# First attention's scores copied out negated, merge's splits moved, Fourier squares tile by tile, last scales loaded early

## The chip, the cores and the metric
The kernel runs on one core of one Trainium2 chip (trn2). Each time is device microseconds of that core from one launch; three timed executions of the kernel before were taken, and one more was profiled. The engines are TensorE (PE; its weight loads stand apart as PEld), VectorE (DVE), ScalarE (ACT), GpSimd (POOL) and SyncE (SP), which issues the transfers here. Each engine works through its own queue in order and waits on semaphores.

## What is computed
512 latent tokens of width 1024 and 256 context tokens pass through a first block of two layers (differential attention in the first, a Fourier mixer in the second, a SwiGLU before and after each) and a second block (three sparse attention branches and a sliding window, gated and merged, then a mixture of 32 experts). The parts that the change touches, in the reference:

```python
def diff_attn_core(q, k, v, lam):
    s = jnp.einsum('bqhcd,bkhcd->bhcqk', q.astype(jnp.float32), k.astype(jnp.float32))
    p = jax.nn.softmax(s * (1.0 / math.sqrt(HEAD_DIM)), axis=-1)
    a = p[:, :, 0] - lam * p[:, :, 1]
    return jnp.einsum('bhqk,bkhe->bqhe', a.astype(v.dtype), v)

def fourier_mix(h, w_f):
    ...
    f = jnp.fft.fft2(hg, axes=(1, 3), norm="ortho").real
    return f.reshape(b, n, d).astype(h.dtype) @ w_f

mix = (gate_a * (o_a @ w_a[l]) + gate_b * (o_b @ w_b[l])) @ w_o[l]
x = x + mix
```

## The kernel before
The kernel is one long program of stages, each a block in which every engine's queue is written out by hand; the engines meet at the end of a block. Semaphores inside a block name how far another engine must be. Large matrix products run on float32 split into a high and a low part, three matmuls for one product; the splits are made by ACT (high, a copy that rounds) and DVE or POOL (low, the difference).

**First attention (lines 1311 to 1550).** 8 heads (hd) with 4 tiles of 128 queries each give 32 tiles u. For tile u and both columns c of differential attention, PE writes scores of 128 queries against 768 keys into `sc`, the first four PSUM banks, one set for all tiles (line 1336; a 512 and a 256 wide matmul per column, each seen as two instructions). DVE takes the negated maximum of each column into `top` (line 1500). ACT reads the scores from PSUM and writes exponentials into `pr[u % 2]` with their sum in `total` (line 1448). DVE forms the weight of the second column (lines 1506 and 1508) and the difference of the columns in place (line 1511). PE turns the difference in six transposes into `tp` (line 1346), ACT copies that to `aT` (line 1428), and for the head before, PE multiplies with the values (line 1355: in three of four tiles, two key blocks each), whose output DVE copies out (line 1479) and ACT squares (line 1435); from the third head on PE sums those squares (line 1362). PE's queue is: scores(0), then for each u scores(u+1), turn(u), a part of the values product. DVE's is: for each u the two maxima, in the last tile of a head the output copy, then the weight and difference. Scores(u) wait until the exponentials of u-1 are done.

**Fourier mixer (lines 1565 to 1779).** Its tail multiplies by `w_f`: PE makes eight output tiles m of 5.4 us each, DVE adds each to the residual `xy` (`residual`, line 1744), ACT squares the tile (`square_tile`, line 254) and DVE adds the square to `square_sum` (`add_square`, line 259). There is one square buffer, so square m waits for the addition of square m-1. The additions stand from residual 4 on, four tiles behind, and the rest behind the last residual. `keep_busy` (line 278) lets PE run matmuls on the identity behind its last product. The next stage begins with PE summing the squares (lines 269 and 272).

**Second block's scales.** `second_gains` (line 1553) is a block of its own between the last feed-forward and `mixer_inputs`: SP loads `gains2` and waits for it, and the others wait for the block to end.

**Branches and merge (lines 2098 to 2690).** In `branches` 16 units u (4 groups t of heads times 4 query tiles) go through scores (PE), bias with maximum (`tensor_tensor_reduce`, line 2251, DVE), exponentials (ACT), weights (DVE), scaling (POOL, line 2221), transposes (PE, line 2168), copies out of PSUM by ACT (line 2328) and DVE (line 2277), value products (PE, line 2187) and the output copy (ACT, line 2306). Between them stand the preparations of the merge: ACT makes the high parts of the outputs of a finished group t (`output_high`, line 2313) at units 4, 8, 12 and after the last, and the high part of the first weight slab at unit 2 (`slab_high`, line 2089); POOL makes that slab's low part in four quarters (units 5 to 8, line 2094) and the outputs' low parts (`output_low`, line 2211). The merge's first matmul needs the slab and the low parts of three of the four groups; the fourth is needed within its first output tile.

Of the kernel before, what the change touches and what calls it, by code (L numbers as in the profile page):

```python
# [14 lines left out]
P = 128  # L15
# [72 lines left out]
def build(nc, io, ctx):  # L88
# [826 lines left out]
    def first_mixer(nxt):  # L915
# [402 lines left out]
        with nc.Block() as block:  # L1318
# [9 lines left out]
            def _(pe):  # L1328
                def scores(u):
                    hd, q = u // QT, u % QT  # L1330
                    if u > 0:
                        pe.wait_ge(fm["exp"].sem, 2 * u)
# [89 lines left out]
            def _(scalar):  # L1422
# [20 lines left out]
                for u in range(tiles):  # L1443
                    if u >= 2:
                        scalar.wait_ge(fm["turned"].sem, u - 1)
                    for c in range(2):
                        scalar.wait_ge(fm["top"].sem, 2 * u + c + 1)
                        scalar.activation(pr[u % 2][:, c, :], sc[:, c, 0:NT], ACT.Exp, bias=top[:, u % 2, c:c + 1],
# [27 lines left out]
            def _(vector):  # L1476
# [17 lines left out]
                for u in range(tiles):  # L1494
                    for c in range(2):
                        vector.wait_ge(fm["scores"].sem, 2 * u + c + 1)

                        if u >= 2:
                            vector.wait_ge(fm["exp"].sem, 2 * (u - 2) + c + 1)
                        vector.reduce_max(top[:, u % 2, c:c + 1], sc[:, c, 0:NT], AX_X, negate=True)\  # L1500
                            .then_inc(fm["top"].sem, 1)
# [51 lines left out]
    def second_gains():  # L1553
        t0 = tables.at
        with nc.Block() as block:
            @block.sync
            def _(sync):
                sync.dma_start(gains2[:], io["gains2"]).then_inc(tables.sem, 16)
                sync.wait_ge(tables.sem, t0 + 16)
        tables.at += 16  # L1560


    feature_table = ring.buf[:, 2, 0:D]

    def fourier_mixer(nxt):
# [21 lines left out]
        with nc.Block() as block:  # L1587
            @block.sync
            def _(sync):
                sync.dma_start(cn, io["dft_token"].rearrange("p c t n -> p (c t) n")).then_inc(tables.sem, 16)  # L1590
# [65 lines left out]
            def _(scalar):  # L1656
# [29 lines left out]
                scalar.wait_ge(tables.sem, t0 + 16)  # L1686
# [8 lines left out]
                for n in range(1, 4):  # L1695
                    w_split(n)
                for m in range(KD):
                    if m == KD - 1:
                        scalar.activation(warm[:, 0:1], eps[:], ACT.Sqrt)
# [16 lines left out]
            def _(vector):  # L1716
# [50 lines left out]
                for m in range(2, KD):  # L1767
                    residual(m)
                    if m >= 4:
                        add_square(vector, m - 4, NX)  # L1770
                for m in range(4, KD - 1):
                    add_square(vector, m, NX)
# [3 lines left out]
        tables.at += 16  # L1776
# [314 lines left out]
    def slab_low(eng, i, w_high, w_low, h0, cols=slice(0, SLOT)):  # L2091
        s = i % 2
        eng.wait_ge(fm["wo_high"].sem, h0 + i + 1)
        eng.tensor_tensor(w_low[s][:, cols], ring.buf[:, s, cols], w_high[s][:, cols].bitcast(F32), ALU.subtract)\
            .then_inc(fm["wo_low"].sem, 1)

    def branches(block, F, V2, kcT, vc, Oab, O_high, O_low, w_high, w_low):
# [109 lines left out]
        def _(gpsimd):  # L2207
            def output_low(t):
                for i, k in enumerate((t, t + TT)):
                    gpsimd.wait_ge(in_high.sem, g0 + 2 * t + i + 1)  # L2210
# [943 lines left out]
```

## Time and profile before

| what | us |
|---|---|
| median of the runs | 3219.08 |
| lowest and highest run | 3218.24, 3228.68 |
| the profiled execution's time | 3211.04 |
| its span in the trace | 3208.9 |
| PE busy | 3009.8 (94%) |
| DVE busy | 1419.1 (44%) |
| ACT busy | 902.6 (28%) |
| POOL busy | 274.2 (9%) |
| mean granted clock of PE | 0.971 of full |

Busy shares are averages over stages with different limits. The first attention's tiles lie between 874 and 1032 us of the span, the Fourier stage's tail before 1986, the scales' block at 2359 to 2361, the branches' end and the merge's start around 2732. In a row of the timeline the first number is the start, the second the length of what is merged into the row (xN instructions, overlapping), and the bracket the idle time ahead of it and who ended it. The granted clock stands between 0.5 (1.2 GHz) and 1.0 (2.4 GHz).

### The profile page before, as it was taken

The page shows a single profiled execution, that of the slowest core. Times are in us where ns is not written, and L with a number is a line of the kernel's source. Part 1 is how long each engine was busy: PE and PEld are TensorE (multiplying, and loading weights), DVE is VectorE, ACT ScalarE, POOL GpSimd, SP SyncE. Part 2 cuts the span into 40 slices and gives each one's busy share as a digit, 9 for nine tenths or more (in the row PEclk, how much of TensorE's full clock was granted, in tenths as well). Part 3 has the DMA queues.
Part 4 walks back from the last instruction along what each step waited for, and adds up shares of the span by engine and source line. Part 5 has one row for each costly group of instructions (what it writes and reads, how often), then busy time and mean ns, then how long its engine had stood idle before and what let it go on. Part 6 is the DMA issues. An engine that isn't in the chain of part 4 may idle for free. (4 is left out here: it accounts for less than half of the span.)

```text
span 3208.9 us, 38033 instructions
## 1 busy us (share of the span) xinstructions
PE 3009.8 (94%) x15018; PEld 2318.0 (72%) x15018; DVE 1419.1 (44%) x2210; ACT 902.6 (28%) x1422; POOL 274.2 (9%) x290
## 2 busy tenths in 40 slices
PE   6999999899988999999999999999999988989995
PEld 4888888777733677888888887888878765764442
DVE  3646463545566465564333343333332267521112
ACT  3211121232255222223222232222233255321111
POOL 1000000001100100001000011000010155012221
PEclk9999999999989899999999999999999989989998
DMA  5323333221000165453222212223232200438895
GB/s 230 131 97 120 106 114 126 70 85 53 27 1 1 66 240 219 164 211 110 92 93 104 80 51 74 97 83 105 84 112 92 111 27 1 165 125 339 357 369 203
DMA packets 78061, 395.79 MB, mean 123 GB/s; under 512 B 17520, under 2 KB 19952, under 8 KB 51312
## 3 DMA queue, kind: packets, MB, share of 16 engines
q1 hardware_dynamic: 66416, 385.65, 32.6%
q0 software_dynamic: 11520, 8.43, 0.8%
q8 instruction: 84, 1.38, 0.2%
q14 instruction: 41, 0.34, 0.0%
HBM read 444.34 MB, written 16.78 MB: 144 GB/s over the span
## 5 line engine op out<-in xcount | busy, mean ns | idle before, releaser
L676 PE MATMUL ps<-h_high_ffn,weights_high_ffn 128*128 128x512 f32 (+1 forms) x1696 | 624.3, 368 | 8.3 <-DVE weights_low_ffn L811 4.1
L677 PE MATMUL ps<-h_low_ffn,weights_high_ffn 128*128 128x512 f32 (+1 forms) x1696 | 623.5, 368 | 0.0
L678 PE MATMUL ps<-h_high_ffn,weights_low_ffn 128*128 128x512 f32 (+1 forms) x1696 | 623.2, 367 | 0.0
L676 PEld LDWEIGHTS ps<-h_high_ffn,weights_high_ffn 128*128 128x128 f32 x1696 | 320.2, 189 | 63.7 <-issue 9.5
L678 PEld LDWEIGHTS ps<-h_high_ffn,weights_low_ffn 128*128 128x128 f32 x1696 | 320.1, 189 | 52.9
L677 PEld LDWEIGHTS ps<-h_low_ffn,weights_high_ffn 128*128 128x128 f32 x1696 | 320.3, 189 | 52.5
L676 PE MATMUL ps<-hidden_high_ffn,weights_high_ffn 128*128 128x512 f32 (+1 forms) x880 | 328.1, 373 | 17.7 <-DVE weights_low_ffn L811 10.4
L760 ACT ACTIVATE weights_high_ffn<-weights 128x2048 fp32r<-128x2048 f32 (+4 forms) x160 | 244.0, 1525 | 346.2 <-PE ps L678 275.5
L811 DVE TENSOR_TENSOR weights_low_ffn<-weights,weights_high_ffn 128x2048 fp32r<-128x2048 f32 (+4 forms) x160 | 289.6, 1810 | 84.2 <-ACT weights_high_ffn L760 82.7
L677 PE MATMUL ps<-hidden_low_ffn,weights_high_ffn 128*128 128x512 f32 (+1 forms) x880 | 326.6, 371 | 0.0
L678 PE MATMUL ps<-hidden_high_ffn,weights_low_ffn 128*128 128x512 f32 (+1 forms) x880 | 326.4, 371 | 0.0
L820 DVE TENSOR_TENSOR tmp<-ps,tmp 128x512 f32<-128x512 f32 x110 | 68.2, 636 | 429.7 <-ACT tmp L770 429.7
L770 ACT ACTIVATE tmp<-ps 128x512 f32<-128x512 f32 x110 | 58.7, 555 | 656.9 <-PE ps L678 653.1
L676 PEld LDWEIGHTS ps<-hidden_high_ffn,weights_high_ffn 128*128 128x128 f32 x880 | 167.6, 190 | 48.7 <-issue 10.3
L835 DVE SCALAR_TENSOR_TENSOR xy<-ps,mods,xy 128x512 f32 (+1 forms) x112 | 72.6, 672 | 261.5 <-PE ps L678 261.1
L678 PEld LDWEIGHTS ps<-hidden_high_ffn,weights_low_ffn 128*128 128x128 f32 x880 | 167.4, 190 | 28.5
L677 PEld LDWEIGHTS ps<-hidden_low_ffn,weights_high_ffn 128*128 128x128 f32 x880 | 167.6, 190 | 28.2
L2811 PE MATMUL ps<-big,work 128*64 128x512 f32 x768 | 169.6, 592 | 1.7 <-DVE work L2877 0.9
L373 DVE CUSTOM_DVE_ANT_0 scratch_ffn<-scratch_ffn 128x1024 f32<-128x1024 f32 x127 | 151.4, 1221 | 1.0 <-DMA scratch_ffn<-in_w_mod 1.0
L2811 PEld LDWEIGHTS ps<-big,work 128*64 128x64 f32 x768 | 65.9, 137 | 100.7 <-issue 100.4
L254 ACT ACTIVATE tmp<-xy 128x512 f32<-128x512 f32 (+3 forms) x64 | 43.9, 686 | 235.6 <-DVE xy L835 149.9
L320 POOL TENSOR_TENSOR weights_low_ffn<-weights,weights_high_ffn 128x512 fp32r<-128x512 f32 x32 | 43.0, 1361 | 779.8 <-ACT weights_high_ffn L311 779.7
(439 smaller groups left out, 4578.3 us busy)
## 6 DMA issues: line engine op xcount, KB each, us to landing
weights<-in_ffn_gu SPq DMA_DIRECT2D x88, 1024.0 KB, 4.9
big<-in_w_exp_gu SPq DMA_DIRECT2D x32, 2048.0 KB, 9.4
scratch_ffn<-in_w_mod SPq DMA_DIRECT2D x35, 1536.0 KB, 6.6
weights<-in_ffn_d SPq DMA_DIRECT2D x24, 768.0 KB, 4.2
weights<-in_w_in SPq DMA_DIRECT2D x16, 1024.0 KB, 4.8
weights<-in_ffn_d SPq DMA_DIRECT2D x24, 640.0 KB, 3.9
weights<-in_w_exp_dn SPq DMA_DIRECT2D x15, 1024.0 KB
hbuf<-in_w_exp_dn SPq DMA_DIRECT2D x12, 1024.0 KB
```

The source lines that it names most:

```text
L254: scalar.activation(last_square[:, 0:cols], x, ACT.Square).then_inc(nm["squared"].sem, 1)
L320: gpsimd.tensor_tensor(quarter(w_low[:, s, :], c), quarter(ring.buf[:, s, :], c), quarter(w_high[:, s, :], c).bitcast(F32), ALU.subtract). ...
L373: vector.tensor_tensor_reduce(mod_w[b][:, j, :] if last else mod_product, mod_w[b][:, j, :], cond_row[:, c, :], 1.0, 0.0, ALU.mult, ALU.ad ...
L676: pe.matmul(out, wh, xh, start=(k == 0), stop=False)
L677: pe.matmul(out, wh, xl, start=False, stop=False)
L678: mm = pe.matmul(out, wl, xh, start=False, stop=(k == n - 1))
L760: scalar.activation(w_high[:, s, 0:n], ring.buf[:, s, 0:n], ACT.Copy).then_inc(high_done[s].sem, 1)
L770: scalar.activation(tmp[:, s, a:a + n], gate_up(s, 0, c), ACT.Silu).then_inc(silu_g[s].sem, 1)
L811: vector.tensor_tensor(w_low[:, s, 0:n], ring.buf[:, s, 0:n], w_high[:, s, 0:n].bitcast(F32), ALU.subtract).then_inc(ring.used[s], 1)
L820: vector.tensor_tensor(tmp[:, s, a:a + n], gate_up(s, 1, c), tmp[:, s, a:a + n], ALU.mult)\
L835: vector.scalar_tensor_tensor(x, down(s, c), g, x, ALU.mult, ALU.add)\
L2811: mm = pe.matmul(ps[b * CAP:(b + 1) * CAP, 2 + n % 2, :], gT[:, k, b * CAP:(b + 1) * CAP], w[:, k, :], start=(k == 0), stop=(k == KD - 1))
```

## The change
Four edits.

1. First attention. DVE's maximum is replaced by one `tensor_tensor_reduce` per column (`negated`) that reads the scores from PSUM, adds a column of zeros, multiplies by -1, writes the result into `pr[u % 2]` and keeps its minimum in `top`. ACT's exponentials then work in place on `pr` with scale -1. Scores(u) wait for `top` of u-1 instead of its exponentials. On DVE negated(u+1) stands ahead of the difference of u, and it waits for the turn that freed `pr` (a wait that ACT had before). PE's queue keeps its order.
2. Fourier tail. On DVE each addition of a square stands behind the next residual; ACT's third weight split stands behind the first square.
3. The load of `gains2` is issued by SP at the start of the Fourier stage, ahead of the token table, whose reader waits for both; the block of its own goes.
4. Merge's preparations. POOL has none of them. ACT makes group 0's high parts at unit 13, the slab's at unit 14, groups 1 and 2 behind its copies of unit 15. DVE makes group 0's low parts at unit 13, the whole slab's at unit 14, and groups 1 to 3 behind its last copy.

```diff
                 def scores(u):
                     hd, q = u // QT, u % QT
                     if u > 0:
-                        pe.wait_ge(fm["exp"].sem, 2 * u)
+                        pe.wait_ge(fm["top"].sem, 2 * u)
...
                 for u in range(tiles):
-                    if u >= 2:
-                        scalar.wait_ge(fm["turned"].sem, u - 1)
                     for c in range(2):
                         scalar.wait_ge(fm["top"].sem, 2 * u + c + 1)
-                        scalar.activation(pr[u % 2][:, c, :], sc[:, c, 0:NT], ACT.Exp, bias=top[:, u % 2, c:c + 1],
+                        scalar.activation(pr[u % 2][:, c, :], pr[u % 2][:, c, :], ACT.Exp, bias=top[:, u % 2, c:c + 1], scale=-1.0,
...
-                for u in range(tiles):
+
+                def negated(u):
                     for c in range(2):
                         vector.wait_ge(fm["scores"].sem, 2 * u + c + 1)
-
                         if u >= 2:
                             vector.wait_ge(fm["exp"].sem, 2 * (u - 2) + c + 1)
-                        vector.reduce_max(top[:, u % 2, c:c + 1], sc[:, c, 0:NT], AX_X, negate=True)\
-                            .then_inc(fm["top"].sem, 1)
+                            vector.wait_ge(fm["turned"].sem, u - 1)
+                        vector.tensor_tensor_reduce(pr[u % 2][:, c, :], sc[:, c, 0:NT], column[:, 0:1].to_broadcast([P, NT]), -1.0, 3e38,
+                                                    ALU.add, ALU.min, top[:, u % 2, c:c + 1]).then_inc(fm["top"].sem, 1)
+
+                vector.wait_ge(fm["column"].sem, 2)
+                negated(0)
+                for u in range(tiles):
+                    if u + 1 < tiles:
+                        negated(u + 1)
                     if u >= QT and u % QT == 3:
                         output(u // QT - 1)
                     vector.wait_ge(fm["exp"].sem, 2 * u + 2)
...
-                sync.dma_start(gains2[:], io["gains2"]).then_inc(tables.sem, 16)
-                sync.wait_ge(tables.sem, t0 + 16)
...
         with nc.Block() as block:
             @block.sync
             def _(sync):
+                sync.dma_start(gains2[:], io["gains2"]).then_inc(tables.sem, 16)
                 sync.dma_start(cn, io["dft_token"].rearrange("p c t n -> p (c t) n")).then_inc(tables.sem, 16)
...
-                for n in range(1, 4):
-                    w_split(n)
+                w_split(1)
+                w_split(2)
                 for m in range(KD):
+                    if m == 1:
+                        w_split(3)
...
                 for m in range(2, KD):
                     residual(m)
-                    if m >= 4:
-                        add_square(vector, m - 4, NX)
-                for m in range(4, KD - 1):
-                    add_square(vector, m, NX)
+                    for i in (0, 1) if m == 2 else (m - 1,):
+                        add_square(vector, i, NX)
...
                 if u in (3, 7):
                     make_alibi(gpsimd, F, u // TT + 2)
-                if 5 <= u < 9:
-                    slab_low(gpsimd, 0, w_high, w_low, h0, slice((u - 5) * SLOT // 4, (u - 4) * SLOT // 4))
-                if u % TT == 1 and u > TT:
-                    output_low(u // TT - 1)
-            output_low(TT - 1)
...
                 copy(of_unit[u][4:])
+                if u == UNITS - 3:
+                    output_low(0)
+                if u == UNITS - 2:
+                    slab_low(vector, 0, w_high, w_low, h0)
+            for t in range(1, TT):
+                output_low(t)
...
-                if u % TT == 0 and u > 0:
-                    output_high(u // TT - 1)
-                if u == 2:
-                    slab_high(scalar, 0, w_high, h0, n0)
...
                 if u + 2 < UNITS:
                     exponentials(u + 2)
+                if u == UNITS - 3:
+                    output_high(0)
+                if u == UNITS - 2:
+                    slab_high(scalar, 0, w_high, h0, n0)
+            for t in range(1, TT - 1):
+                output_high(t)
             output(UNITS - 1)
             output_high(TT - 1)
```

## Rows read from the trace of the kernel before

**Rows 1.** The page: granted clock of PE in 40 slices of the span, tenths.
```profile
PEclk9999999999989899999999999999999989989998
```

**Rows 2.** One line's instructions, maxima and differences: count, min/median/max ns, first and last start.
```profile
L1500 DVE TENSOR_REDUCE top<-ps x64: 947/951/959, 874.4 to 1028.5; 128x1 f32<-128x768 f32 x64
...
L1511 DVE SCALAR_TENSOR_TENSOR first_prob<-first_prob,total x32: 1017/1019/1021, 877.8 to 1031.2; 128x768 f32<-128x768 f32 x32
```

**Rows 3.** Timeline of one attention tile: start, us, engine line operation, idle before.
```profile
905.11 1.02 DVE L1511 SCALAR_TENSOR_TENSOR first_prob<-first_prob,total 128x768 f32<-128x768 f32 x1
...
906.18 0.87 PE L1346 MATMUL ps<-ident,first_prob 128*128 128x128 f32 x6
906.26 1.82 DVE L1500 TENSOR_REDUCE top<-ps 128x1 f32<-128x768 f32 x2
...
906.89 1.88 PE L1355 MATMUL ps<-first_turned,V 128*128 128x512 f32 x4
...
909.52 0.16 DVE L1506 RECIPROCAL total<-total 128x1 f32<-128x1 f32 x1 [1.43 <-ACT first_prob L1448]
...
909.54 1.56 PE L1336 MATMUL ps<-K,Q 64*128 64x512 f32 x8 [0.77 <-ACT first_prob L1448]
...
909.98 1.02 DVE L1511 SCALAR_TENSOR_TENSOR first_prob<-first_prob,total 128x768 f32<-128x768 f32 x1
```

**Rows 4.** One line's instructions on PE, values product and turn: min/median/max ns.
```profile
L1355 PE MATMUL ps<-first_turned,V x96: 592/592/1062, 902.3 to 1038.9; 128*128 128x512 f32 x96
...
L1346 PE MATMUL ps<-ident,first_prob x192: 272/273/477, 879.2 to 1032.9; 128*128 128x128 f32 x192
```

**Rows 5.** Timeline, the first scores and the first maxima.
```profile
872.83 1.56 PE L1336 MATMUL ps<-K,Q 64*128 64x512 f32 x8 [2.86 <-PEq L992]
...
874.40 1.82 DVE L1500 TENSOR_REDUCE top<-ps 128x1 f32<-128x768 f32 x2 [1.33 <-PE ps L1336]
```

**Rows 6.** One line's instructions: `tensor_tensor_reduce` with 1024 elements, min/median/max ns.
```profile
L373 DVE CUSTOM_DVE_ANT_0 scratch_ffn<-scratch_ffn x127: 1217/1221/1225, 82.8 to 1438.2; 128x1024 f32<-128x1024 f32 x127
```

**Rows 7.** Timeline of DVE in the branches: the same instruction with 512 elements.
```profile
2705.28 0.68 DVE L2251 CUSTOM_DVE_ANT_0 work<-ps,hbuf 128x512 f32<-128x512 f32 x1
```

**Rows 8.** Lines view, 880 to 1035 us: busy, mean ns, idle before.
```profile
L1479 DVE COPY first_out<-ps 128x512 f32<-128x512 f32 x7 | 4.8, 692 | 5.0 <-PE ps L1355 5.0
```

**Rows 9.** Windows view, first head: engines' busy us, granted clock, DMA share, GB/s.
```profile
877.00:902.40 25.40, 17.33 (x71) 9.42 (x72) 17.12 (x25) 12.37 (x23) 0.00 (x0) 0.73 0.00 1
```

**Rows 10.** Timeline of PE in the first head, a turn and the scores.
```profile
879.24 1.54 PE L1346 MATMUL ps<-ident,first_prob 128*128 128x128 f32 x6
...
882.25 2.93 PE L1336 MATMUL ps<-K,Q 64*128 64x512 f32 x8 [1.47 <-ACT first_prob L1448]
```

**Rows 11.** Lines view of PE, 877 to 902.4 us.
```profile
L1336 PE MATMUL ps<-K,Q 64*128 64x512 f32 x20 | 7.6, 847 | 10.7 <-ACT first_prob L1448 10.7
L1346 PE MATMUL ps<-ident,first_prob 128*128 128x128 f32 x30 | 6.3, 366 | 0.0
```

**Rows 12.** Timeline at the end of the Fourier stage.
```profile
1979.33 0.75 DVE L1744 SCALAR_TENSOR_TENSOR xy<-ps,mods,xy 128x512 f32<-128x512 f32 x1 [4.10 <-PE ps L1601]
...
1985.12 0.63 ACT L254 ACTIVATE tmp<-xy 128x512 f32<-128x512 f32 x1 [0.73 <-DVE tmp L259]
...
1986.06 1.84 PE L269 MATMUL ps<-ones,tmp 128*128 128x1 f32 x8 [4.76 <-PEq L1587]
```

**Rows 13.** Timeline of PE at two other borders: ahead of Fourier stage, behind the scales.
```profile
1862.01 1.02 PE L269 MATMUL ps<-ones,tmp 128*128 128x1 f32 x8 [0.30 <-PEq L619]
...
2361.42 1.02 PE L269 MATMUL ps<-ones,tmp 128*128 128x1 f32 x8 [2.39 <-PEq L1555]
```

**Rows 14.** Timeline in the branches and at the merge's start.
```profile
2700.18 1.15 ACT L2313 ACTIVATE branch_out_high<-hbuf 128x512 fp32r<-128x512 f32 x2
...
2731.29 0.42 DVE L2277 COPY weights<-ps 128x256 f32<-128x256 f32 x1 [0.98 <-PE ps L2168]
...
2732.80 0.50 PE L2608 MATMUL ps<-branch_out_high,merge_w_high 128*128 128x512 f32 x1 [0.49 <-ACT hbuf L2306]
```

More of the change, by code:

```diff
@@ L1551, in first_mixer @@
             fm[name].at += n
[L1553 to L1557, printed above, removed]
-                sync.dma_start(gains2[:], io["gains2"]).then_inc(tables.sem, 16)
-                sync.wait_ge(tables.sem, t0 + 16)
-        tables.at += 16
     feature_table = ring.buf[:, 2, 0:D]
@@ L1685, in _ @@
                     input_high(k)
-                scalar.wait_ge(tables.sem, t0 + 16)
+                scalar.wait_ge(tables.sem, t0 + 32)
                 for i in range(4, units):
@@ L1775, in fourier_mixer @@
         squares_taken()
-        tables.at += 16
+        tables.at += 32
         for c, n in zip(names, (KD, KD, KD, 5, 5, units + KD, units + KD, units + KD, 4, 4, KD, KD)):
@@ L2089, in slab_high, with slab_low @@
         scalar.activation(w_high[s], ring.buf[:, s, :], ACT.Copy).then_inc(fm["wo_high"].sem, 1)
-    def slab_low(eng, i, w_high, w_low, h0, cols=slice(0, SLOT)):
+    def slab_low(eng, i, w_high, w_low, h0):
         s = i % 2
         eng.wait_ge(fm["wo_high"].sem, h0 + i + 1)
-        eng.tensor_tensor(w_low[s][:, cols], ring.buf[:, s, cols], w_high[s][:, cols].bitcast(F32), ALU.subtract)\
+        eng.tensor_tensor(w_low[s], ring.buf[:, s, :], w_high[s].bitcast(F32), ALU.subtract)\
             .then_inc(fm["wo_low"].sem, 1)
@@ L2207, in _ @@
         def _(gpsimd):
-            def output_low(t):
-                for i, k in enumerate((t, t + TT)):
-                    gpsimd.wait_ge(in_high.sem, g0 + 2 * t + i + 1)
-                    gpsimd.tensor_tensor(O_low[:, k, :], Oab[:, k, :], O_high[:, k, :].bitcast(F32), ALU.subtract)\
-                        .then_inc(in_low.sem, 1)
             make_alibi(gpsimd, F, 1)
@@ L2278, in copy, with output_low @@
                                        ps[:, 6 + c % 2, 0:2 * P * len(chunks[c][1])]).then_inc(bm["copied_vec"].sem, 1)
+            def output_low(t):
+                for i, k in enumerate((t, t + TT)):
+                    vector.wait_ge(in_high.sem, g0 + 2 * t + i + 1)
+                    vector.tensor_tensor(O_low[:, k, :], Oab[:, k, :], O_high[:, k, :].bitcast(F32), ALU.subtract)\
+                        .then_inc(in_low.sem, 1)
             bias(0)
@@ L2614, in _ @@
                     if m % 2 == 0:
-                        pe.wait_ge(fm["wo_low"].sem, l0 + 4 + m // 2)
+                        pe.wait_ge(fm["wo_low"].sem, l0 + 1 + m // 2)
                     if m >= 4:
@@ L2624, in _ @@
                     if m % 2 == 0:
-                        pe.wait_ge(fm["wo_low"].sem, l0 + 8 + m // 2)
+                        pe.wait_ge(fm["wo_low"].sem, l0 + 5 + m // 2)
                     if m >= 4:
@@ L2984, in build @@
     own = stage_buffers("_2", ("big",))
-    second_gains()
     F = big[:, 0:16 * NX].rearrange("p (k n) -> p k n", k=16)
```

## The prediction

> **What bounds the kernel now.** I read the page first: TensorE (PE) carries most of the span and its granted clock is full in nearly every slice [rows 1]. Averages settle little here, since three of the four edits lie at stage borders and the fourth in the one stretch where PE alternates with others: the 32 query tiles of the first attention. Its length comes from the lines view: first maximum at 874.4, last difference at 1031.2 us, so 156.8 us, or 4.9 a tile [rows 2].
>
> The order of time inside one tile shows what sets that 4.9 [rows 3]. The two maxima (1.82) follow the previous difference at once, the exponentials of both columns follow, and the reciprocal starts 1.43 after the maxima ended; then 0.46 to the difference (1.02), then the next maxima. PE lies beside this: the transposes of the previous tile at 906.18 and the values product at 906.89 run while VectorE (DVE) takes the maxima, and the next scores at 909.54 run while DVE takes reciprocal and difference. So PE's queue and DVE's queue overlap almost entirely.
>
> **Part 1, attention: who waits for what.** PE's queue is unchanged: scores(u+1), turn(u), values product, scores(u+2), turn(u+1). Scores(u+1) now wait for the copy of tile u and not for its exponentials, which is the intent. But DVE's queue changes too: it becomes negated(u+1), then the difference of u. Negated(u+1) needs scores(u+1). Scores(u+1) stand on PE behind turn(u-1) and the values product. Turn(u-1) needs difference(u-1). So: difference(u-1), turn(u-1), values product, scores(u+1), negated(u+1), difference(u), turn(u): a ring of one tile in which every step of PE and every large step of DVE stands once, none beside another. Before, the ring over PE spanned two tiles. Queued behind the waiting negated(u+1) on DVE are the copy of a head's output and difference(u); behind turn(u) on PE are the values product and the next scores.
>
> The ring at full clock, step by step:
> - difference's end to turn: 905.11 + 1.02 = 906.13 to 906.18, 0.05; turn to the next PE work 0.71 (906.18 to 906.89) [rows 3];
> - values product, in 3 of 4 tiles: four matmuls, 1.88 in all with the last taking 0.592 [rows 3, 4], so (1.88 - 0.592)/3 = 0.43 apart, 4 x 0.43 = 1.72;
> - scores' start to DVE's start on them: 872.83 to 874.40, 1.57 [rows 5];
> - negated: the trace has this instruction with 1024 elements at 1.22 and, from PSUM, with 512 at 0.68 [rows 6, 7]; 768 lie halfway, 0.95 each, 1.90 for two. A second operand that repeats one element is shown nowhere: I bound the instruction by 0.92 (three quarters of 1.22) and 1.22 (as dear as 1024), and take 0.95, which is also what the maxima take (0.951) [rows 2];
> - a wait already met 0.1, 0.46 to the difference (909.52 to 909.98), difference 1.02 [rows 3].
> Sum without values product 0.05 + 0.71 + 1.57 + 1.90 + 0.1 + 0.46 + 1.02 = 5.81; with it 7.53. The exponentials, which now read what DVE copied, cost nothing: the two run beside PE's 2.3 to 4 us, even if reading there cost a third more, so the 1.43 of waiting goes, and what is late next is the scores.
>
> Between the first and the last difference there are 31 steps, the last of which needs no scores. 30 x 5.81 = 174.3; 20 values products x 1.72 = 34.4; 6 output copies in the ring x 0.69 [rows 8] = 4.1; 6 out_sums of two such matmuls, 0.86 each, = 5.2: 218.0. Ahead of the first difference: negated(0) 1.90 + 0.1, scores(1) 1.57, negated(1) 1.90, 0.56 = 6.0. The last step: 1.02 + 0.69 + 0.56 = 2.3. Together 226.3 against 156.8: **+69.5** at full clock. The bounds of the new instruction move this by -2 or +16.
>
> **The clock.** In this ring PE stands still during DVE's part, 1.90 + 0.1 + 0.46 + 1.02 and the 0.05 behind it, some 3.5 us in each tile, where [rows 3] shows it still for well under 1. The nearest stretch is the first head, 877 to 902 us, which has no values products: PE waits 10.7 us for ACT in its five tiles [rows 11], some 2 us a tile, and the granted clock averages 0.73, that is, it goes to and fro between 2.4 and 1.2 GHz [rows 9]. What the low level costs: scores of one tile 2.93 against 1.56 [rows 5, 10], 1.37; a turn 1.54 against 0.87 [rows 3, 10], 0.67; a values product another 1.72; an out_sums 0.86. If all ran low: 30 x (1.37 + 0.67) + 34.4 + 5.2 = 100.8. What share runs low: in that stretch the 512-column scores took 847 ns on average, between 592 at full and 1062 at low level [rows 4, 11] (this pair is that of the values product, of the same columns), 54%; the transposes 366 between 273 and 477 [rows 4, 11], 46%. I take the upper, 0.55, since the idle pieces get longer: **+55**, bounds 0 and 101.
>
> **Part 2, Fourier tail.** The last residual starts at 1979.33; additions and squares then alternate until the last square at 1985.12, and PE starts the next stage at 1986.06 [rows 12]. Between lie the residual's 0.7, four additions and three squares: 5.1, some 1.45 for an addition with its square. With each addition behind the next residual only the last pair remains and three go, 3 x 1.45 = 4.35: **-4.35**. PE's filling matmuls behind the last product end at 1981.3 (4.76 idle before 1986.06), just before the border would come (1981.7), so that the whole of it counts. PE then doesn't fall to the low level either: the two sums' first took 1.84 here and 1.02 at the like border of 1862 [rows 12, 13], twice 0.8: -1.6 (bounds 0 and -2). ScalarE's (ACT) third split stands behind one square now; it waits there for its load anyway, PE wants it three slabs later, and it costs nothing. Sum **-6.0**.
>
> **Part 3, scales.** PE waits 2.4 us for the block with the load, until 2361.42; at the border without one they start 0.3 behind PE's last matmul [rows 13]: **-2.1**. The load moves ahead of the token table on SyncE's queue, one issue of some 0.3 us; no view of waits names that table, whose first reader is ACT behind four products, and uncovered it would be +0.3.
>
> **Part 4, merge.** Off ACT: two splits (1.15) at three places where a copy for PE queues behind them [rows 14], and one slab, from GpSimd (POOL) the slab's quarters and the low parts. If ACT was late at all three, 3 x 1.15 = 3.5; if the slab and POOL were late too, up to twice that; nothing if others were. Added: one pair at the third last unit, +1.15 in front of the next copy; and at the end DVE must make the low parts of two pairs behind its last copy (2731.29 + 0.42 = 2731.7, then four of some 0.6 each, an estimate from the 0.68 of [rows 7], = 2734.2), while PE began the merge at 2732.80 [rows 14]: +1.5. Sum 2.65 - 3.5 - 1 (a little of the slab's and POOL's) = **-2**, bounds +3 and -6. The last pair's low part and slab stay hidden behind the merge's first matmuls.
>
> **Sum.** The profiled execution took 3211.04. +69.5 + 55 - 6.0 - 2.1 - 2 = +114.4: 3325. The median of the runs shown is 8.0 above that execution (3219.08), so 3333 on that scale; I say 3334.
>
> **Rivals.**
> (a) The copy frees the banks early and scores run ahead of the turn, as the edit means; the ring is then DVE's own work, 1.90 + 0.1 + 0.46 + 1.02 + 0.69/4 = 3.65 a tile, 117 against 157 us, and with the borders' 10: 3219 - 50 = 3169, **faster**. It decides if scores(u+1) get past turn(u-1) and the values product on PE. Against it: the program's order, and that in [rows 3] PE never does so. 3%. On this the Trainium skill ("TensorE: Matmul & The Clock Gate", "Step-by-step: what each phase is for") says that only weight loads are pulled ahead and matmuls stay in program order. By that rule a few tenths of a weight load per tile could go, and rival (a) could not happen.
> (b) The low level holds through the whole loop, as each tile starts behind an idle piece: +100.8 for the clock, 3379. For it: idle pieces 3.5 us long against some 2 in the first head. Against it: the head's scores are already low only half the time, and values products lengthen each busy piece. 10%. The same page ("HAM oscillation — how this bites in real kernels") tells of a kernel whose every tile started cold behind its wait; that rule gives this rival.
> (c) The clock stays full, because the values products fill PE for 4 us at a time: 3279. Against it: the 0.73 of [rows 9] with shorter idle pieces. 7%.
> (d) The loop is serial but a step hides that I count, such as the scores' tail; within 0.3%, only if 115 us were wrong. 2%.
>
> **How the numbers follow.** Forecast 78%, (a) 3%, (b) 10%, (c) 7%, (d) 2%. The range 3290 to 3382 runs from about a quarter of the clock's cost to all of it, and takes in the new instruction's bounds (+16) and the merge's. A measurement of this kernel tells about 0.3% (10 us) from none: faster 3%, same 2%, slower 95%.
>
> **What would show it.** The trace of after should have the first loop at some 280 us; maxima gone, in their place pairs near 0.95 each; DVE waiting for PE's scores before each pair, 2.3 to 4 us; PE waiting for the difference before each turn, over 3 us; exponentials waited for by nobody; granted clock between 0.6 and 0.85 there. Borders near 0.3 us of PE idle after the Fourier stage and the last feed-forward. Wrong if scores start before the previous turn, or if the new instruction takes 1.5 us.

## The result and the profile after

| what | before | after |
|---|---|---|
| median of the runs, us | 3218.66 | 3311.66 |
| lowest and highest run, us | 3214.24, 3228.68 | 3304.02, 3315.73 |
| the profiled execution's time, us | 3211.04 | 3304.02 |
| its span, us | 3208.9 | 3302.2 |

After over before is 1.0282, with a 95% interval of 1.0251 to 1.0312: 93 us slower in the medians and 93.3 in the spans. The page of the kernel after, its span, engines and the 40 slices (PE's busy tenths, then its granted clock):

```profile
span 3302.2 us, 38053 instructions
...
PE 3033.8 (92%) x15018; PEld 2321.7 (70%) x15018; DVE 1421.1 (43%) x2283; ACT 907.2 (27%) x1422; POOL 261.8 (8%) x278
...
PE   6999999899756699999999999999999988989995
...
PEclk8999999999878889999999999999999999999998
```

PE is busy 0.5 to 0.7 in four slices in a row, 826 to 1156 us (a slice is 82.6), and the clock stands at 0.7 to 0.8 in them, where before it had 0.8 or more [rows 1]. Stage borders show where time was added or saved. The first instruction of a stage on PE starts this much later than before: behind the first attention 113.6 us (1109.37 to 1223.01), ahead of the Fourier stage 113.7, behind it 109.6 (1986.06 to 2095.66), behind the block with the scales 105.4 (2361.42 to 2466.80), at the branches' first scores 104.2, at the merge's first matmul 94.7 (2732.80 to 2827.53), at the end 93.3. So the first attention costs 113.6 and three smaller gains give 20 back.

**First attention.** One line's instructions, the new one and the difference (count, min/median/max ns, first and last start):

```profile
L1499 DVE CUSTOM_DVE_ANT_0 first_prob<-ps,column x64: 951/956/959, 875.9 to 1135.2; 128x768 f32<-128x768 f32 x64
...
L1516 DVE SCALAR_TENSOR_TENSOR first_prob<-first_prob,total x32: 1017/1019/1020, 881.6 to 1142.4; 128x768 f32<-128x768 f32 x32
```

From the first to the last difference 260.8 us against 153.4 before [rows 2]. Waits of the kernel after, 880 to 1138 us (total us, times, longest):

```profile
DVE first_prob L1499 <- PE ps L1336: 153.9, 31, 6.8
...
ACT first_prob L1446 <- DVE top L1499: 118.6, 31, 6.0
PE ps L1346 <- DVE first_prob L1516: 106.3, 31, 3.9
```

DVE waits 153.9 us for PE's scores and PE 106.3 for DVE's difference, each once a tile, and nobody waits for the exponentials. The timeline shows the ring closed (weight loads and ACT left out). The scores at 906.34 and the turn at 912.58 run at the low clock, the scores at 917.26 and the turn at 922.13 at the full one; a values product stands between the difference at 911.51 and the next:

```profile
906.34 2.93 PE L1336 MATMUL ps<-K,Q 64*128 64x512 f32 x8
...
909.30 0.96 DVE L1499 CUSTOM_DVE_ANT_0 first_prob<-ps,column 128x768 f32<-128x768 f32 x1 [4.49 <-PE ps L1336]
...
910.18 0.95 DVE L1499 CUSTOM_DVE_ANT_0 first_prob<-ps,column 128x768 f32<-128x768 f32 x1
...
911.06 0.16 DVE L1511 RECIPROCAL total<-total 128x1 f32<-128x1 f32 x1
...
911.51 1.02 DVE L1516 SCALAR_TENSOR_TENSOR first_prob<-first_prob,total 128x768 f32<-128x768 f32 x1
...
912.58 1.54 PE L1346 MATMUL ps<-ident,first_prob 128*128 128x128 f32 x6 [3.31 <-DVE first_prob L1516]
...
913.91 3.41 PE L1355 MATMUL ps<-first_turned,V 128*128 128x512 f32 x4
...
917.26 1.56 PE L1336 MATMUL ps<-K,Q 64*128 64x512 f32 x8
...
918.85 0.96 DVE L1499 CUSTOM_DVE_ANT_0 first_prob<-ps,column 128x768 f32<-128x768 f32 x1 [6.32 <-PE ps L1336]
...
922.13 0.88 PE L1346 MATMUL ps<-ident,first_prob 128*128 128x128 f32 x6 [3.31 <-DVE first_prob L1516]
```

No step of PE lies beside a large step of DVE any more, unlike in [rows 3]. PE stands still for 3.31 us ahead of each of these turns. The windows view (busy us of PE, weight loads, DVE, ACT, POOL, then granted clock) of the loop before, then of the loop after, and of two pieces of it, without and with values products:

```profile
874.00:1032.00 158.00, 127.52 (x534) 61.82 (x530) 109.09 (x168) 86.66 (x166) 0.00 (x0) 0.91 0.00 1
...
876.00:1138.00 262.00, 153.85 (x524) 72.02 (x525) 105.44 (x228) 91.52 (x165) 0.00 (x0) 0.81 0.00 0
...
876.00:909.00 33.00, 17.90 (x64) 9.75 (x64) 16.61 (x33) 14.77 (x25) 0.00 (x0) 0.71 0.00 1
...
1014.00:1049.00 35.00, 20.45 (x70) 9.62 (x70) 13.86 (x34) 12.25 (x24) 0.00 (x0) 0.85 0.00 1
```

**The borders and the merge.** Timeline of the kernel after: end of the Fourier stage, start of the stage behind the last feed-forward, start of the merge.

```profile
2092.97 0.75 DVE L1742 SCALAR_TENSOR_TENSOR xy<-ps,mods,xy 128x512 f32<-128x512 f32 x1 [4.10 <-PE ps L1597]
2093.64 0.68 DVE L259 TENSOR_TENSOR tmp<-tmp 128x512 f32<-128x512 f32 x1
...
2095.66 1.02 PE L269 MATMUL ps<-ones,tmp 128*128 128x1 f32 x8 [0.72 <-PEq L1582]
...
2466.80 1.02 PE L269 MATMUL ps<-ones,tmp 128*128 128x1 f32 x8 [0.30 <-PEq L619]
...
2824.89 3.69 DVE L2268 TENSOR_TENSOR branch_out_low<-hbuf,branch_out_high 128x512 fp32r<-128x512 f32 x6
...
2827.53 0.47 PE L2607 MATMUL ps<-branch_out_high,merge_w_high 128*128 128x512 f32 x1 [2.06 <-DVE branch_out_low L2268]
```

From the last residual to PE's next stage 2.69 us against 6.73 [rows 12]; behind the scales PE stands still for 0.30 instead of 2.39 [rows 13]; at the merge it waits 2.06 for DVE's low parts, where it had waited 0.49 [rows 14].

### The profile page after: what moved, and what is told of

Its sections match the earlier page's. It is cut to its first block and busy times, and to the rows that moved or that the text cites. A ratio compares the mean times of both kernels' runs of the same rounds, so it can differ in the third digit from the quotient of the medians.

```text
span 3302.2 us, 38053 instructions
## 1 busy us (share of the span) xinstructions
PE 3033.8 (92%) x15018; PEld 2321.7 (70%) x15018; DVE 1421.1 (43%) x2283; ACT 907.2 (27%) x1422; POOL 261.8 (8%) x278
## 5 line engine op out<-in xcount | busy, mean ns | idle before, releaser
L676 PEld LDWEIGHTS ps<-hidden_high_ffn,weights_high_ffn 128*128 128x128 f32 x880 | 167.7, 191 | 50.7 <-DVE weights_low_ffn L811 11.6
L1346 PE MATMUL ps<-ident,first_prob 128*128 128x128 f32 x192 | 37.8, 350 | 108.5 <-DVE first_prob L1516 108.5
L1499 DVE CUSTOM_DVE_ANT_0 first_prob<-ps,column 128x768 f32<-128x768 f32 x64 | 58.8, 955 | 156.7 <-PE ps L1336 156.7
```

The costliest lines, as they stand in the source:

```text
L676: pe.matmul(out, wh, xh, start=(k == 0), stop=False)
L1346: mm = pe.transpose(tp[:, m * P:(m + 1) * P], pr[u % 2][:, 0, m * P:(m + 1) * P], ident[:])
L1499: vector.tensor_tensor_reduce(pr[u % 2][:, c, :], sc[:, c, 0:NT], column[:, 0:1].to_broadcast([P, NT]), -1.0, 3e38, ALU.add, ALU.min, top[ ...
```

## Experiments

The theory throughout is that of the prediction: DVE's new order, against PE's kept one, makes a serial ring. Ratios are to the kernel before on the same chip, with 95% intervals.

**Which part carries the loss.** `e1_attention_only` is before with edit 1 alone; `e2_without_attention` is before with edits 2 to 4.

> The kernel before with the attention's part of the change alone. Serial-ring theory: the first loop grows as in the changed kernel (first pass over scores to last difference 266 us against 157), all else stays, so about +113 us on before, ratio 1.035. Rival, that the borders and the merge carry part of the loss: clearly under +100. Rival, that the other three edits give nothing: the same time as the changed kernel, +93.

> The changed kernel with the attention as before; the Fourier tail, the scales' load and the merge's preparations as changed. If the three gain what the two traces show (Fourier tail and the clock behind it 6.2, scales 2 to 3, branches and merge 8), 17 to 20 us less than before, ratio 0.994. By my prediction's terms: 10 less, 0.997. Rival, that the shift behind them is chance: no difference.

Measured: e1 3326.74 us, 1.0345 (1.0296 to 1.0394), +109; e2 3194.41 us, 0.9932 (0.9910 to 0.9953), which is -22 by the ratio. The differences of e1 run from 878.4 to 1141.1 us, 262.7. The first attention carries the whole loss. The other three edits gain twice what their 10 us in the prediction said; below they are taken apart.

**Undo DVE's order alone.** `e3_dve_order_back` keeps the new instruction, the exponentials in place and the earlier release of PE, and only puts negated(u) back directly ahead of the difference of u:

```diff
-                negated(0)
                 for u in range(tiles):
-                    if u + 1 < tiles:
-                        negated(u + 1)
+                    negated(u)
```

> The changed kernel with one thing undone: on DVE negated(u) stands directly ahead of the difference of u, as the maxima did before; the copy into pr, the new wait of the scores and all else stay. If DVE's order closes the ring: the loop falls from 266 us to that of before or a little less (first to last difference 150 to 155 us), time as before less the 20 us of the other three edits. Rival, that the copy with its waits is dear wherever it stands: the loop stays over 200 us.

Measured: 3188.49 us, 0.9919 (0.9895 to 0.9944); by the ratios, 0.9919 against 1.0282, 117 us below the kernel after. Difference line, then two waits of this kernel (882 to 1027 us), and the windows view of its loop:

```profile
L1514 DVE SCALAR_TENSOR_TENSOR first_prob<-first_prob,total x32: 1017/1019/1019, 882.3 to 1026.6; 128x768 f32<-128x768 f32 x32
```

```profile
DVE total L1509 <- ACT first_prob L1446: 27.2, 24, 1.1
...
PE ps L1346 <- DVE first_prob L1514: 15.9, 24, 1.0
```

```profile
882.00:1027.00 145.00, 117.28 (x526) 56.15 (x522) 105.44 (x227) 86.65 (x162) 0.00 (x0) 0.98 0.00 1
```

First to last difference 144.3 us, less than the 153.4 of before and than the 150 to 155 expected: one call put back turns the loss into a gain. DVE waits again for exponentials, 1.1 us a tile (1.43 in [rows 3]), but PE waits for the difference only 15.9 us, and the clock is 0.98 where before has 0.91. How the 9 us below before divide between the clock and the earlier scores was not told apart. So neither the instruction nor the in-place exponentials nor PE's earlier release costs anything; the order on DVE does.

**The clock by itself.** `e4_pe_filled` is the kernel after with ten matmuls on the identity ahead of each turn, whose result nothing reads, so that PE does not stand still. They wait for ACT's copy of the last turn.

```diff
                         scores(u + 1)
+                    if u > 0:
+                        pe.wait_ge(fm["turned_copied"].sem, u)
+                    for _ in range(10):
+                        pe.matmul(ps[:, 5, 2 * P:3 * P], ident[:], ident[:], start=True, stop=True)
                     turn(u)
```

> The changed kernel with ten identity matmuls (some 2.4 us at full clock) on PE ahead of each turn, in time in which PE waits for DVE's difference; they compute nothing that is used. If the clock carries the part of the loss that goes beyond the ring at full clock: granted clock near 1.0 in the loop, loop about 219 us against 266, so 40 to 48 us less than the changed kernel, still some 45 more than before. Rival, that clock is not what costs: same time as the changed kernel, or longer by what the fillers push out.

Measured: 3268.00 us, 1.0167 (1.0137 to 1.0196). The difference line and the windows view of this kernel:

```profile
L1520 DVE SCALAR_TENSOR_TENSOR first_prob<-first_prob,total x32: 1017/1019/1020, 881.1 to 1100.0; 128x768 f32<-128x768 f32 x32
```

```profile
876.00:1100.00 224.00, 191.68 (x1162) 128.46 (x1163) 105.91 (x232) 92.21 (x166) 0.00 (x0) 1.00 0.00 1
```

The clock is full in the whole loop and the loop is 218.9 us instead of 260.8. The added matmuls are not in the way: PE still stands still behind them until DVE's difference is there, as this turn shows (31 such waits in the loop):

```profile
912.30 0.88 PE L1346 MATMUL ps<-ident,first_prob 128*128 128x128 f32 x6 [0.89 <-DVE first_prob L1520]
```

The difference between the two loops is 41.9 us for the clock; the ratios, 1.0282 and 1.0167, put the whole kernel 37 us lower, and their intervals leave some 14 us either way. The ring itself is untouched: DVE still waits 111.5 us for scores (880 to 1100 us), and 50 us of loss against before (3217.83) stay, though the other three edits give some 20 back. The ring at full clock thus costs some 70.

**Keep DVE's order and turn PE's too.** `e5_scores_ahead` lets PE make scores of u+2 ahead of turn(u):

```diff
                 scores(0)
+                scores(1)
                 for u in range(tiles):
-                    if u + 1 < tiles:
-                        scores(u + 1)
+                    if u + 2 < tiles:
+                        scores(u + 2)
                     turn(u)
```

> The changed kernel with PE's queue turned round: scores(u+2) stand ahead of turn(u). If the place of the scores on PE is the cause: PE and DVE overlap again; the ring is difference, turn 0.9, negated 1.8, difference 1.5, 4.2 to 4.4 a tile, loop 135 to 145 us, so 120 to 130 less than the changed kernel and 30 to 40 less than before, ratio to before 0.989. Rival, that the copy itself or its two new waits on DVE cost the time: the loop stays over 200 us.

Measured: 3203.14 us, 0.9964 (0.9938 to 0.9989); first to last difference 158.1 us (886.1 to 1044.2), clock 0.90. The loss is gone, as it must be if the ring was the cause, but the loop is longer than expected. One wait of this kernel (884 to 1045 us), then its timeline:

```profile
DVE first_prob L1500 <- PE ps L1346: 50.8, 29, 2.9
```

```profile
915.08 1.02 DVE L1517 SCALAR_TENSOR_TENSOR first_prob<-first_prob,total 128x768 f32<-128x768 f32 x1
...
916.26 0.87 PE L1346 MATMUL ps<-ident,first_prob 128*128 128x128 f32 x6
...
917.31 0.96 DVE L1500 CUSTOM_DVE_ANT_0 first_prob<-ps,column 128x768 f32<-128x768 f32 x1 [1.21 <-PE ps L1346]
```

With two `pr` buffers negated(u+2) can start only when turn(u) has read the first, so DVE waits 1.2 us for the turn, and more while the clock is low. The next difference starts at 919.52, so this step, at full clock, is 4.44 us.

**One buffer more.** `e8_three_buffers` is e5 with a third `pr` buffer, in memory that is free at this stage, so that negated(u+2) no longer waits for turn(u):

```diff
-        pr = [placed(f"first_prob{b}", (120 + 6 * b) * K1, [P, 2, NT]) for b in range(2)]
+        pr = [placed(f"first_prob{b}", (120 + 6 * b) * K1, [P, 2, NT]) for b in range(2)] + [placed("first_prob2", 24 * K1, [P, 2, NT])]
...
-                        if u >= 2:
+                        if u >= 3:
                             vector.wait_ge(fm["exp"].sem, 2 * (u - 2) + c + 1)
-                            vector.wait_ge(fm["turned"].sem, u - 1)
+                            vector.wait_ge(fm["turned"].sem, u - 2)
```

> Scores ahead of the turn on PE as in the run before it, and a third buffer for pr, so that negated(u+1) no longer waits for turn(u-1). In the run before, DVE waited 1.2 us in each tile of 4.44 for that turn. If that wait is what is left at full clock: 3.7 to 4.0 a tile there, loop 130 to 145 us against 158. Rival, that PE's own queue at a low clock is the limit by then: the loop stays near 155 us.

Measured: 3179.53 us, 0.9886 (0.9863 to 0.9909). First to last difference 132.0 us (886.0 to 1018.0). One wait of this kernel and its windows row:

```profile
DVE first_prob L1500 <- PE ps L1336: 23.4, 24, 3.0
```

```profile
884.00:1018.00 134.00, 115.57 (x522) 55.76 (x522) 104.42 (x228) 86.85 (x162) 0.00 (x0) 0.97 0.00 1
```

This is the fastest of all and beats both kernels: 1.1% below before and by the ratios 127 us below after. Here DVE is busy 104 of 134 us. The 117 us that rival (a) gave DVE's own work are not reached. From the third head on the steps are 3.14, 3.49, 4.01 and 6.34 us (the last head's final one 4.86), and in the long one DVE waits for PE twice, for scores and then for the values product whose output it copies:

```profile
930.95 0.96 DVE L1500 CUSTOM_DVE_ANT_0 first_prob<-ps,column 128x768 f32<-128x768 f32 x1 [1.74 <-PE ps L1336]
...
933.48 0.69 DVE L1478 COPY first_out<-ps 128x512 f32<-128x512 f32 x1 [0.69 <-PE ps L1355]
```

**Filling where PE is the supplier.** `e9_three_buffers_filled` is e8 with five identity matmuls, unread, behind each turn that has no values product:

```diff
                     turn(u)
+                    if not (u >= QT and u % QT < 3) and u + 3 < tiles:
+                        pe.wait_ge(fm["turned_copied"].sem, u + 1)
+                        for _ in range(5):
+                            pe.matmul(ps[:, 5, 2 * P:3 * P], ident[:], ident[:], start=True, stop=True)
```

> The same with five identity matmuls (1.2 us, not used) behind each turn that no values product follows, where PE idles some 2 us. If the clock's falls behind those pieces cost the rest: granted clock near 1.0 in the loop, 5 to 15 us less than the run with three buffers alone, loop 120 to 130 us. Rival: the fillers delay the scores behind them by as much as the clock gives.

Measured: 3190.30 us, 0.9914 (0.9888 to 0.9940), 11 us above e8. The windows row of its loop:

```profile
881.00:1021.00 140.00, 125.85 (x622) 66.61 (x622) 102.71 (x225) 86.25 (x162) 0.00 (x0) 1.00 0.00 1
```

The clock is full, yet the loop is 139.7 us instead of 132.0: the added matmuls and their wait for ACT stand in front of scores that DVE wants. From the third head on the step of 3.49 us in e8 is 4.82 here, six times, which is the whole 8 us, and the others are as in e8, so the full clock gives nothing there. The same trick that gave 42 us in e4 costs 8 here. Where the other 3 us lie is not told apart: in its profile the branches' clock was 0.81 against 0.89 in e8, by chance or not, and their stretch 156.1 us against 145.1.

**The small edits.** `e10_borders_only` is before with edits 2 and 3, `e6_merge_only` before with edit 4.

> The kernel before with the Fourier tail's edit and the scales' load alone. By the two traces: Fourier tail 4.1 and the low clock behind it about 2, scales 2.1 and what follows 1: 8 to 10 us less than before, ratio 0.997. By my prediction's terms: 8.1. Rival, that the border is hidden by something else later: no difference.

> The kernel before with the merge's edit alone (high parts on ACT and low parts on DVE both moved as in the change). In the profiles so far the stretch from the branches' first scores to the merge's first matmul took 152.7 and 163.6 us with before's order at granted clocks of 0.89 and 0.79, and 143.2, 144.2, 151.1 and 156 us with the new order at 0.93, 0.91, 0.83 and 0.81. If the edit itself gives 6 us at a like clock, as these suggest, 5 to 9 us less than before, ratio 0.998. By my prediction's term: 2 less, not to be told from before. Rival, that only the chance of the clock differs: no difference.

Measured, 12 runs each against 23 of before: e10 3207.50 us, 0.9964 (0.9946 to 0.9981), by the ratio -11.6; e6 3212.33 us, 0.9970 (0.9953 to 0.9988), by the ratio -9.7, with an interval of -15 to -4. Together -21, as e2. In e10 the Fourier stage is 120.39 us between its two borders (1865.17 to 1985.56) against 124.05, and the stretch behind it up to the next border 370.24 against 375.36. Of those 5.1 us 2.1 are the scales' idle time; some 2.4 of the other 3 stand right behind the Fourier border, where each of the two sums took 1.02 us instead of 1.84 and a group of eight matmuls behind them 1.1 instead of 1.9.

**Where the merge's edit gains.** Its surplus over the predicted 2 us was not explained, so `e7_lows_on_dve` moves only the low parts off POOL to DVE and leaves ACT's splits where they were; one profiled run.

> The kernel before with, of the merge's preparations, only the low parts moved from POOL to DVE as in the change; ACT makes the high parts where it did before. From the first score matmul of the branches to the merge's first matmul: 152.7 us before, 143.2 in the changed kernel. If POOL's load was what held the units back, 143 to 146 here; if ACT's high parts ahead of its copies were, as my prediction had it, 150 or more.

Measured: 3207.26 us in one run, beside 3212.59 for before on that chip; from the branches' first scores to the merge 145.8 us against 152.7. The two stretches ran at different clocks, 0.92 here and 0.89 before:

```profile
2581.90:2727.70 145.80, 120.76 (x976) 81.17 (x976) 117.30 (x448) 88.15 (x331) 78.04 (x120) 0.92 0.04 15
```

An estimate for the old order at 0.92, by a line through before and e1 (163.6 at 0.79), is 149.4. So the low parts alone give some 3.6 us; e10, with the old order too, lies 3 us under that line (150.7 at 0.88), so this estimate is rough. A row of PE in the lines view of that stretch tells how long the value products waited for a copy by ACT or by DVE; the kernel before, e7, and e6:

```profile
L2187 PE MATMUL ps<-weights,rope 128*64 128x128 f32 x416 | 38.0, 306 | 23.6 <-ACT weights L2328 13.1 <-DVE weights L2277 10.4
```

```profile
L2187 PE MATMUL ps<-weights,rope 128*64 128x128 f32 x416 | 37.2, 300 | 17.5 <-ACT weights L2329 12.3 <-DVE weights L2266 5.0
```

```profile
L2187 PE MATMUL ps<-weights,rope 128*64 128x128 f32 x416 | 39.2, 312 | 14.3 <-ACT weights L2325 8.0 <-DVE weights L2266 6.1
```

In the three profiles with the old order (before, e1, e10) PE waits for ACT 13.1, 10.8, 11.4 and for DVE 10.4, 9.0, 8.8; in the eight with the new one (after, e2, e3, e4, e5, e6, e8, e9) 7.8 to 8.8 and 5.0 to 6.8. The means fall by 3.5 us each. e7, with ACT as before, loses only DVE's part. So of PE's waiting ACT's splits cost 3.5 and POOL's low parts another 3.5, and the second comes through DVE. A likely way, from the timeline of the kernel before, DVE and POOL alone:

```profile
2656.56 1.83 POOL L2077 TENSOR_TENSOR hbuf<-tmp,slopes 128x512 f32<-128x512 f32 x2
...
2657.66 0.76 DVE L2264 TENSOR_SCALAR stat<-stat 128x8 f32<-128x8 f32 x1
...
2659.02 1.55 DVE L2269 TENSOR_SCALAR work<-work,stat 128x31 f32<-128x31 f32 x2
2659.27 1.26 POOL L2094 TENSOR_TENSOR merge_w_low<-weights,merge_w_high 128x512 fp32r<-128x512 f32 x1
...
2660.49 2.19 POOL L2221 TENSOR_TENSOR work<-work,stat 128x128 f32<-128x128 f32 x6
```

An operation of DVE on eight elements takes 0.76 us and ends (2658.42) when POOL's ends (2658.39); that work of POOL the edit leaves where it is. The pair on 31 elements ends at 2660.57, when POOL's quarter of the slab ends at 2660.53. It is the same with POOL's low parts of the outputs: an operation of DVE on two elements (line 2256) runs 1.18 us to 2639.62, and POOL's pair (line 2211) ends at 2639.60. The quarter also stands on POOL in front of the scaling at 2660.49; but PE's own waiting for the scaling is no shorter without it (2.2 us before, 3.6 in e7). The same small group in the lines view, before and then e7 (count, busy us, mean ns, idle before):

```profile
L2255 DVE TENSOR_SCALAR stat<-stat 128x8 f32<-128x8 f32 x16 | 7.9, 493 | 0.6
```

```profile
L2244 DVE TENSOR_SCALAR stat<-stat 128x8 f32<-128x8 f32 x16 | 6.0, 378 | 0.5
```

That POOL holds DVE up is read from these rows; no run shows that the 3.5 us come by it, and most of the stretching stays in e7. The Trainium skill ("SBUF — State Buffer", "SBUF: two separate sides") says that POOL and DVE share a pair of memory ports, which whoever starts first holds for its whole instruction, where DVE's instruction runs in a mode with two ports or, against one of POOL that reads SBUF, has two inputs there. The rows agree with that as far as they go: DVE's end is POOL's end, within 0.04 us three times. No row shows the mode in which DVE ran.

## Why the prediction was right, and where its sizes were off

**Who waits for what in the first attention: right.** The ring of one tile, difference, turn, values product, scores, negated, difference, is what the timeline after shows. e1, e3 and e5 bear it out from three sides: the edit alone carries the loss, taking away DVE's order removes it, and turning PE's queue to match removes it as well. The instruction took 0.956 us where I had 0.95, between its bounds. PE's matmuls never ran past the turn, so rival (a) did not happen; e8 shows that its condition was PE's order, which the edit left as it was. DVE's waits were longer than the 2.3 to 4 us that I said to look for (153.9 over 31 is 5.0): at full clock, in e4, they are 2.45 without and 4.17 with a values product, and 5.13 with the sum of squares as well.

**The length at full clock: right within 2 us, with single terms off both ways.** e4 runs the same ring at full clock and has 224.6 us from the first negated copy (875.39) to the last difference, against my 226.3. The term for DVE's pair and its wait was too long: the second of the pair starts 0.88 behind the first, not 0.95, and the reciprocal 0.88 behind that, so 1.76 instead of 2.0. PE's side was too short by nearly half of that: the scores start 0.80 behind a turn where I had 0.71 (927.69 to 928.50 in e4). A step is 5.68 us without and 7.40 with a values product against my 5.81 and 7.53, some 4 us in the loop. The last step made up for most of it, 4.75 us where I had 2.3: it needs no scores, but its output copy waits for the turn and the values product, and I had put that wait at nothing. So part of the closeness is luck.

**The clock: 42 us, not 55.** The step that failed is the share at the low level, 0.55, taken from the first head. It was the right place to look for the kind of effect and the wrong one for its size, since it has no values products: the piece of after without them has 0.71, near the 0.73 of [rows 9], the next piece 0.74 and the later ones 0.81 to 0.85. Step by step against e4, the ten steps of after without a values product are 1.2 to 2.0 us longer, where 2.04 would be all low, and the twenty with one 0 to 2.2 us longer, where 3.76 would be; six of those twenty lose nothing. What I had argued against rival (b), that values products lengthen PE's busy pieces, would count against my own share too. 42 of my 100.8 is 0.42. The range's lower end, 3290, was 11 us above rival (c), a tenth of the 100.8 and not a quarter. Rival (b) needed every tile low and rival (c) none; the 0.81 of the loop speaks against both. On the page "TensorE: Matmul & The Clock Gate" ("HAM oscillation — how this bites in real kernels") of the Trainium skill each tile of the kernel told of there starts cold behind its wait; by the timeline after some of ours did (the turn at 912.58 took 1.54 us) and others did not (0.88 at 922.13).

**Fourier tail: right.** Between the borders -4.1 in the kernel after and -3.7 in e10, where I had -4.35; PE stood still 0.72 and 0.41 us instead of 0.3. The clock behind the border gave 2.1 in the kernel after and some 3 in e10, where I had 1.6. Together about 6.2 and 6.7 against 6.0.

**Scales: right.** Idle 2.39 to 0.30, -2.1; SP's earlier issue of the load shows nowhere.

**Merge: the sum of -2 was too small.** By the ratio of e6 it is -9.7, between -15 and -4. At the same granted clock it looks smaller: at 0.89 the stretch from first scores to merge is 152.7 us with the old order and 145.1 with the new one (e4, e8), at 0.88 it is 150.7 (e10) with the old, and by a line between e5 (151.2 at 0.86) and e8 about 147 with the new. e6's own profile has 151.5 at 0.85, where the rough line through before and e1 gives 157 for the old order. So 4 to 8 us, an estimate. ACT's term for the three places was 3.5, and PE's waiting for ACT fell by 3.5; the low parts' +1.5 at the merge's start was right (2.06 - 0.49 = 1.6). The step that failed is "a little of the slab's and POOL's" at 1: PE's waiting for DVE's copies fell by 3.5 when the quarters and low parts left POOL, as e7 shows; that they had stood in DVE's way is what the rows above suggest. The last 1.15 that I had added for the split at the third last unit is within ACT's net 3.5 and did not show on its own.

**The sum.** Predicted +114.4: 124.5 for the attention, -6.0, -2.1, -2. Measured in the spans +93.3: +113.6 for the attention, -4.1 and -2.1 of clock, -2.1 (and 1.2 in the stages behind), -9.5 from the branches to the merge's start, -1.4 behind it. The attention's length was missed by 10.9: 1.7 at full clock and 13.1 for the clock, less 3.9 that I had not counted at its two ends. Of these 1.5 lie ahead of the loop, where the first scores took 2.93 us instead of 1.56, as they also do in e2, which keeps the old attention, so the edit is not their cause; 2.4 lie behind the last difference, where the last turn and values products ran in part at the low clock. The merge was missed by 7.5, in one pair of traces with clocks of 0.93 and 0.89, so part of that is the clock. Both misses point to the same side and make up most of the 21 us.

## What to carry to other kernels

When a step is moved forward in one engine's in-order queue, write down the other engine's queue next to it and walk round the ring: here one moved call on DVE, ahead of the step that PE was waiting for, put every step of two engines in a row, and the same call was worth keeping once PE's queue was turned by one tile as well and had a third buffer. An idle piece of PE that comes once a tile costs twice, for itself and for the low clock behind it (42 of 114 us here). In these two cases matmuls that fill it paid where nothing on PE waited to be made (e4) and cost where something did (e9). Work parked on POOL because POOL has time need not be free for DVE.

## What the runs showed of the hardware that I had not expected

- The branches' length follows the granted clock from one execution to the next. Windows rows of that stretch for the kernel after, e1 and e9:

```profile
2684.00:2827.50 143.50, 119.24 (x976) 80.06 (x977) 118.63 (x448) 88.30 (x331) 77.96 (x120) 0.93 0.04 16
```

```profile
2694.20:2857.80 163.60, 138.42 (x976) 92.35 (x976) 116.45 (x440) 86.73 (x329) 87.30 (x130) 0.79 0.03 13
```

```profile
2560.10:2716.20 156.10, 134.90 (x976) 89.57 (x976) 119.60 (x448) 88.42 (x331) 78.03 (x120) 0.81 0.04 14
```

  e1 has the old order of the merge's preparations, the other two the new one, which alone spans 143.5 us at 0.93 to 156.1 at 0.81. An edit there of a few us can't be read from one pair of traces; twelve runs of e6 against 23 of before set it apart from none.
- Two `tensor_tensor_reduce` behind each other, of 0.956 us each, start 0.88 us apart, and the small read of the accumulator between them (0.08) costs nothing.
- Operations of DVE on 2 to 8 elements a partition took up to 1.2 us where POOL was at work, and 0.15 to 0.38 in the median of their line (line 2255 of before, 16 of them: 171/248/1197 ns at least, in the median and at most).
